# Two weight buffers and eleven ring slots in a two-layer hybrid block with product-key experts

## The edit

W shrinks from three buffers to two. The ring grows from ten slots to eleven. `LEAD`, which says how many tokens ahead of the one in work the requests go, rises from 8 to 9. The three `w_in` tiles of `KV1B` are loaded for themselves instead of being found in W, and the tiles of `KV1A` are released when `KV1A` has read them. A place in the ring that holds rows for the normalisation of layer 1 follows the new number of slots.

```diff
-SLOTS = 10
+SLOTS = 11
 QUERY_SLOTS = 8
...
-NW = 3
-LEAD = 8
+NW = 2
+LEAD = 9
...
-KV1B = Front(1, 1, UNITS_K + UNITS_V[1:2] + [UNITS_GKV[0], UNITS_GKV[2]], False, (1,), KV1A)
+KV1B = Front(1, 1, UNITS_K + UNITS_V[1:2] + [UNITS_GKV[0], UNITS_GKV[2]], False, (1,))
...
-            return ring[:, (0, 2)[l], :].rearrange("p (r d) -> p r d", r=2)
+            return ring[:, (0, 2 * TOK % SLOTS)[l], :].rearrange("p (r d) -> p r d", r=2)
...
-                if r.weights:
-                    return
-                last = a if r is not KV1A else at_of["front", KV1B]
                 for n, u in enumerate(r.units):
                     if n + 1 == len(r.units) or r.units[n + 1][1] != u[1]:
-                        wtile(a["unit"], last.at("unit", n + 1), w_in[r.l, u[1]])
+                        wtile(a["unit"], a.at("unit", n + 1), w_in[r.l, u[1]])
...
                 for n, (kind, tile, blk, dst) in enumerate(r.units):
-                    if r.weights:
-                        slot = front_slots[tile]
-                    elif not n or r.units[n - 1][1] != tile:
-                        slot = front_slots[tile] = arrived()
+                    if not n or r.units[n - 1][1] != tile:
+                        slot = arrived()
```

More of the change, by code:

```diff
@@ L67, with __init__ @@
 class Front:
-    def __init__(self, layer, stream, units, own, tiles=tuple(range(TT)), weights=None):
-        self.l, self.s, self.units, self.own, self.tiles, self.weights = layer, stream, units, own, tiles, weights
+    def __init__(self, layer, stream, units, own, tiles=tuple(range(TT))):
+        self.l, self.s, self.units, self.own, self.tiles = layer, stream, units, own, tiles
         self.t0, self.nt = tiles[0], len(tiles)
@@ L880, in norm_rows_made @@
                     row(at[q], cols[:, l, R_L1 + q * KD:R_L1 + (q + 1) * KD]).then_inc(lnrow_p, 1)
-            front_slots = {}
             def front(r):
```

## The program it belongs to

```python
for i in range(DEPTH):                                   # DEPTH = 2
    pc = modulate(xc, sh1_c, sc1_c) @ w_in[i] + b_in[i]   # context: projections
    pl = modulate(x, sh1_l, sc1_l) @ w_in[i] + b_in[i]    # latent: conv, attention, Fourier, GQA, gates
    ...
    mix = merge_branches(y_a, y_b, y_c, y_d, l_gate, w_branch_a[i], ..., w_out[i])
    x = layer_norm(DEEPNORM_ALPHA * x + g1_l * mix, ln1_g[i], ln1_b[i])
    ffn = peer_ffn(modulate(x, sh2_l, sc2_l), peer_wq[i], peer_k1[i], peer_k2[i], peer_u[i], peer_v[i])
    x = layer_norm(DEEPNORM_ALPHA * x + g2_l * ffn, ln2_g[i], ln2_b[i])
    if i < DEPTH - 1:
        ...                                              # the same for the context xc

def peer_ffn(u, wq, k1, k2, eu, ev):                      # per token: 8 heads x 16 experts of 16384
    ...
    h = gelu(einsum('thkd,td->thk', eu[eidx], xc))        # 128 gathered rows of u, then of v
    return einsum('thkd,thk->td', ev[eidx], g * h)
```

## Where the time went without the edit

| | before |
|---|---|
| time, median of 3 runs | 2991.45 us (2982.92 to 2992.35) |
| profiled execution: its time / its span | 2984.76 us / 2982.9 us |
| busy: TensorE / VectorE / ScalarE / GpSimd | 80% / 63% / 16% / 24% |
| DMA, read from memory | 1018.66 MB, 344 GB/s over the span |
| of all DMA: expert rows (queue q0) | 805.36 MB |
| chain that ended last | TensorE 52%, DMA 21%, VectorE 20% |

### Its profile

How to read it: one execution, slowest core, us unless ns; L and a number is a source line. 1 busy time by engine, 2 the same in 40 slices (tenths; PEclk the granted TensorE clock), 3 DMA queues, 4 the chain that set the end, 5 groups by cost and what they waited for, 6 DMA issues and landing times.

```text
span 2982.9 us, 34831 instructions
## 1 busy us (share of the span) xinstructions
PE 2376.2 (80%) x11960; PEld 1316.6 (44%) x11960; DVE 1882.3 (63%) x6191; ACT 469.6 (16%) x1139; POOL 726.0 (24%) x779
## 2 busy tenths in 40 slices
PE   7989997888999778678979978887797576766565
PEld 6878894444655445124545543332696111121111
DVE  2879987776555557857854455655457855555555
ACT  3151131233010111012010012221331000000000
POOL 0000003233223222332223223332002333333332
PEclk8999997788999889568989997765898556565656
DMA  8718858998999989888999999998445999999996
GB/s 317 267 61 323 314 209 328 382 403 335 405 383 416 400 321 364 341 333 353 379 395 420 421 402 398 405 395 353 181 145 228 379 362 413 403 370 418 409 401 279
DMA packets 155376, 1029.87 MB, mean 345 GB/s; under 512 B 19136, under 2 KB 29888, under 8 KB 34496
## 3 DMA queue, kind: packets, MB, share of 16 engines
q0 software_dynamic: 110592, 805.36, 66.8%
q1 hardware_dynamic: 31648, 209.70, 18.1%
q10 hardware_dynamic: 12960, 12.59, 1.3%
HBM read 1018.66 MB, written 8.91 MB: 344 GB/s over the span
## 4 chain that ended last, share of the span: by engine, by line
PE 52%; DMA 21%; DVE 20%; issue 3%; ACT 3%; POOL 1%; ACTq 0%; SPq 0%; DVEq 0%; POOLq 0%
DMA ring<-in_peer_uv,eT 19%; PE PS L1486 13%; DVE ring L2680 8%; PE PS L996 8%; PE PS L1470 6%; PE PS L917 5%; PE PS L1108 2%; PE PS L1023 2%; PE PS L1042 2%; PE PS L919 2%; POOL ring L807 1%; PE PS L1085 1%; PE PS L1216 1%; PE PS L874 1%; PE PS L1318 1%
## 5 line engine op out<-in xcount | busy, mean ns | idle before, releaser
L2680 DVE CUSTOM_DVE_ANT_0 ring<-ring,PS 128x512 f32<-128x512 f32 x1536 | 992.9, 685 | 771.2 <-PE PS L1470 587.2
L807 POOL DMA_INDIRECT ring<-in_peer_uv,eT x768 | 724.4, 943 | 2225.6 <-PE PS L1486 1367.5
L1470 PE MATMUL PS<-xr,onesb 3*128 3x512 bf16 x1536 | 508.7, 471 | 385.3 <-DVE hcol L2680 319.8
L1486 PE MATMUL PS<-ring,zcol 128*32 128x512 f32 x3072 | 563.5, 871 | 88.0 <-DVE zcol L2690 86.5
L1470 PEld LDWEIGHTS PS<-xr,onesb 3*128 3x128 bf16 x1536 | 103.0, 95 | 898.6 <-DVE hcol L2680 481.3
L1486 PEld LDWEIGHTS PS<-ring,zcol 128*32 128x32 f32 x3072 | 101.4, 140 | 362.8 <-issue 219.8
L996 PE MATMUL PS<-uT,W 128*128 128x256 f32 x1024 | 246.4, 389 | 0.0
L1985 ACT ACTIVATE ge<-hdot 128x4 f32<-128x4 f32 x192 | 39.5, 206 | 1218.4 <-DVE hdot L2685 1218.4
L996 PEld LDWEIGHTS PS<-uT,W 128*128 128x128 f32 x1024 | 191.6, 192 | 48.2 <-issue 23.3
L2060 DVE CUSTOM_DVE_ANT_0 ring<-ring 128x1024 f32<-128x1024 f32 x160 | 190.3, 1222 | 8.2 <-DMA ring<-in_w_rows 4.1
L917 PE MATMUL PS<-uT,W 128*128 128x256 f32 (+1 forms) x672 | 157.6, 388 | 7.8 <-ACT uT L1570 7.4
(11 more groups left out here) (358 smaller groups left out, 2298.3 us busy)
## 6 DMA issues: line engine op xcount, KB each, us to landing
ring<-in_w_rows SPq DMA_DIRECT2D x40, 1024.0 KB, 8.0
W<-in_w_in SPq DMA_DIRECT2D x30, 1024.0 KB, 9.6
W<-in_w_gate SPq DMA_DIRECT2D x16, 1408.0 KB, 7.5
W<-in_w_gate SPq DMA_DIRECT2D x16, 1280.0 KB, 7.8
W<-in_w_out SPq DMA_DIRECT2D x20, 1024.0 KB, 5.0
W<-in_w_gate SPq DMA_DIRECT2D x16, 1152.0 KB, 10.4
ring<-in_w_q SPq DMA_DIRECT2D x16, 1024.0 KB, 13.5
xr<-xrows ACTq DMA_DIRECT2D x768, 6.0 KB
```

Of the source, the lines that this page charges most:

```text
L807: pool.indirect_dma_start(ring[:, slot, :], None, (peer_uv0, peer_uv1)[b.l], bass.IndirectOffsetOnAxis(eT[:, f % 2, t:t + 1], 0)).then_inc ...
L1470: T.matmul(bank(x_banks[i]), onesb[p0:p0 + 3, 0:1].to_broadcast([3, P]), xr[p0:p0 + 3, g % 2, h * 512:(h + 1) * 512], start=True, stop=Tru ...
L1486: last = T.matmul(PS[k * NR:(k + 1) * NR, (6 + h) * 512:(7 + h) * 512], zcol[:, g % 2, k, NR - 1 - at:2 * NR - 1 - at], ring[:, slot, D + ...
L2680: V.tensor_tensor_reduce(out=u_half, in0=u_half, in1=bank(x_banks[2 * (q * TOK + n) + h]), scale=1.0, scalar=0.0, op0=ALU.mult, op1=ALU.ad ...
```

## Measured

The kernel now needs 1.0% more time.

The changed kernel takes 3021.11 us (median of 4 runs, 3010.08 to 3025.08) against 2988.68 us of the kernel before in the same comparison: ratio 1.0104, 95% interval 1.0072 to 1.0137. It is slower, by about 32 us. The profiled execution has a span of 3023.3 us.

What follows compares the result with a forecast made beforehand. With experts, transfer bandwidth was taken as the bound late in the kernel. Losses of 6 + 8 + 3 + 7 = 24 us less 12 gained made 2991 into 3003 us; the prediction was 3001 us, range 2976 to 3022.

Steps and rivals of the forecast that it cites:

- With experts beside, transfers are the bound, and one more slot moves no byte sooner; it gives 12 us, from cover at pauses of the release.: Tile changes and starts of turns: the slot gives 2.6 us of cover at four or five places, 12 us in all.
- A tile costs half of landing plus use: 6 us in the merge, 4 in the projection after it.: Layer 1, two buffers: merge tiles take 3.7 us against 2.8, losing 6 us; output projection tiles 4.7 against 4.0, losing 4.
- The first modulation tiles lose 3 us.: First ada tiles: perhaps 3 us lost by the same rule of half of landing plus use.
- The output projection of layer 0 loses 4 us.: Output projection in layer 0: as much lost as in layer 1, 4 us.
- The reload costs 7 us: Last keys' weights, 3 MB more: two tiles in the saturated stretch cost 5 us, the third after its buffer is read 2.
- No term at all for tiles in the stretches with experts.: Stretches woven with experts: the sum held no loss for tiles waiting at two buffers, apart from the last keys' weights.
- The strongest way to the other side: 500 to 1500 us: the slot fills about 100 us idle transfer time, a quarter returns, giving 2978 us; faster had 0.23.

## Review

### Why the prediction was right in its direction and short in its size

The prediction said slower, 3001 us with a range to 3022. Measured were 3021.11 us, 32 us over the kernel before and just inside the range. **The main cause of the slowdown is TensorE's wait for weight tiles at two buffers.** The idle time of its matmuls that such a transfer ended rose from 5.8 us to 31.1 us in the traces. With a free slot of the ring lent as third buffer in the three stretches that have no experts beside them (modulation weights, output projection of layer 0, merge and output projection of layer 1), and all else as changed, the kernel fell from 1.0104 to 1.0022 of the kernel before, from 3021 to 2995 us. With two buffers and ten slots it took 3032.4 us, with three buffers, ten slots and the same reload of the last keys' weights 2992.1 us.

Point by point:

- **With experts beside, transfers are the bound, and one more slot moves no byte sooner; it gives 12 us, from cover at pauses of the release.** The size was near: 16 us with two buffers (1.0158 with ten slots, 1.0104 with eleven) and 15.5 us with a third lent (1.0074 and 1.0022). VectorE's wait for expert rows fell from 184.7 to 166.1 us. Where each microsecond is gained was not isolated. The tail did run at a DMA share of 1.01 before and after, but it wasn't without gain: between 2400 and 2800 us of the kernel before, the three traces with eleven slots made up 3.4 to 3.8 us on it, and the three other traces with ten fell back by 0.2 to 1.7.
- **A tile costs half of landing plus use: 6 us in the merge, 4 in the projection after it.** The rule held. From its first matmul to its last the merge took 30.9 us in place of 22.3, 8.6 us more: its matmuls' waits for tiles rose by 6.3 us, and 8 of its 96 matmuls ran at about twice their time (772 ns at most, in place of 379), which made 2.2 us. The projection itself took 3.8 us more. Left out were that slower clock and the handover between the two: the first tile of the projection was asked for only when VectorE had read out the last merge tile but one, and landed 4.80 us later, so that TensorE stood idle for 2.9 us in place of 1.0. All together the traces have 14.4 us for the forecast 10, and the third buffer lent there alone gave 15 us (3006.1 us against 3021.1).
- **The first modulation tiles lose 3 us.** This is the term that was mis-sized most: the first projection started 9.5 us later (56.37 us, before 46.90), and this was gone when the third buffer was lent. The rule for a steady round does not cover a start. TensorE has other work until 16.3 us, and until then the kernel before had fetched three tiles and the changed one two. The queue works in order, so the context's tokens, which stand behind the third tile, were late as well: asked for at 17.8 us, before at 4.0. In these GB/s of the first 40 us, in slices of 1 us, the changed kernel's transfers stand still from 10 to 17 us; the kernel before moved the third tile and the context's tokens then:

```profile
GB/s 0 8 95 195 172 426 410 393 442 238 0 0 0 0 0 0 0 0 139 246 442 377 414 410 455 434 311 262 352 270 90 139 221 401 295 131 336 418 270 270
```

```profile
GB/s 0 7 92 256 131 319 418 377 418 434 410 422 406 426 270 86 4 106 131 426 410 410 442 418 410 434 434 410 295 262 385 356 190 61 274 414 408 420 438 459
```

  After that the matmuls waited 3.6 and 3.4 us for the third and fourth tile. The clock fell too: granted 0.50 from 28 to 46 us, the lower of its two levels (1.2 GHz), where the kernel before had 0.69 from 28 to 37, and the matmuls of the modulation took 13.5 us in place of 10.9. The latents' tokens stand in the queue behind the last modulation tile, which waits for a buffer; they were asked for at 39.55 us in place of 29.65, and the first projection waits for their normalisation. So the delay reached the projections through the order of the queue. What a transfer costs beside its bytes is a part of it: a tile of 1.05 MB that TensorE waited for landed in 4.65 us, and 1.05 MB at the 426 GB/s of a full slice is 2.5 us, so some 2 us are not bytes. The Trainium skill, page "DMA: Bandwidth & Descriptors", section "Anatomy of one DMA — SWDGE (gpsimd) path", puts a fixed cost of about 2 us on a transfer that GpSimd issues, most of it completion. This tile was issued by SyncE, which that section doesn't speak of; its 2 us are near that figure.
- **The output projection of layer 0 loses 4 us.** About right: 2.6 us in the trace, from 11.1 us behind at 360 us to 13.7 at 430.
- **The reload costs 7 us**, 5 of bytes and 2 of the third tile's wait. With three buffers it cost 0.0015 [-0.0004, 0.0034], 4.5 us, an interval from -1 to 10 us: it doesn't contradict the size, and doesn't test it closely. The third tile's wait comes with two buffers only. There a matmul waited 1.4 us for it, and the lag grew by 1.7.
- **No term at all for tiles in the stretches with experts.** This step failed. The sum took it that a tile has time enough to land while experts run beside it. From three buffers to two, with ten slots and the reload in both, the kernel went from 1.0015 to 1.0158 of the kernel before, 43 us. The three stretches without experts are 25 us of it by the times (1.0158 without the lent buffer, 1.0074 with it), or 28 if 15 us for the last back part are taken from the times and 13.4 for the early stretches from the traces. So 15 to 18 us lie elsewhere. Where is open. The longest wait for a tile there is at the first part of the last keys and values, whose uses are half as wide (128 columns) while a tile lands in 9.6 to 10.3 us. View of W in the changed kernel, 1800 to 1860 us, where the wait is listed once for the matmul and once for its weight load:

```profile
  DMA W<-in_w_in: 7.7, 2
...
  PEld PS L911: 4.0, 1
  PE PS L911: 3.7, 1
...
DMA to landing us min/median/max: 9.6/9.7/10.3
```

  That is 3.7 us of idle matmuls, but it can't be booked as a loss: the kernel with three buffers, ten slots and the last keys' weights loaded again, which has no such wait there, fell behind by 5.3 us over the same stretch (1800 to 1850 us of the kernel before), and the two kernels with two buffers and nothing lent by 7.1 and 4.1 us. At the last keys the 1.7 us named above come with two buffers only. The attention ahead of the last merge ran at a low clock in the trace that gives the 18 us, and that may be up to some 7 us of them. The rest no trace shows.

Together, by the times: 25 us of waits where no experts run, 18 us of two buffers elsewhere, 4.5 us for the reload, and 16 us back from the slot make 31.5 us; since each is a difference of the same ratios, they must add up to the measured 0.0104. The prediction had 17, 0, 7 and 12 for these. So its total is short by the start, by the lower clock and the handover in the last back part, and by the term that it lacked.

The strongest way to the other side was that the slot fills the idle transfer time between 500 and 1500 us, and a quarter of 100 us comes back. It isn't settled: with eleven slots the kernel was 0.8 us earlier at 1500 us than with ten in one pair of traces, and 10.5 us in the pair with a third buffer lent, while two executions of the same instructions were 15.7 us apart there. The whole 25 us came in neither.

### What to carry to other kernels

Count the buffers of a weight stream in the stretches where nothing else covers a landing, and count them at the ends too: before the first use, every buffer is a tile fetched for nothing, and what stands in the same queue behind a tile waits with it; and at a change from one kind of tile to the next the last buffer's release is the next one's request. The steady round, half of landing plus use for two buffers, gave 3.7 us a tile against 3.9 measured in the merge; the start (9.5 us for 3 forecast) and the handover (2 us) came on top. Don't take it that tiles are covered where other work runs beside them: two buffers cost 15 to 18 us more there, which was not forecast and not located. Before waits of two engine rows are added up, see whether they are the same idle time. A buffer that is wanted only for a few stretches need not be paid for all through: a slot of another pool that is idle at the time gave back 24.5 us of the loss and kept the slot's gain.

### What the runs showed of the hardware that was not expected

- The ring's eleventh slot shortened the kernel by 16 us though the tail's DMA share was 1.01 before. VectorE's waits for expert rows fell by 19 to 29 us, and in the tail itself, between 2400 and 2800 us, the traces with eleven slots made up 3.4 to 3.8 us on the kernel before.
- Two executions of the same instructions on the same data were 15.7 us apart by the middle of the kernel, while the medians of the two kernels (three buffers and ten slots, with the last keys' weights kept or loaded again) are 5 us apart. A step at one matmul, 5 to 7 us of late rows of x near 1106 us, is in every other trace here and not in that of the kernel before; comparing only the two traces would have booked it to the change.
- TensorE's granted clock in the attention ahead of the last merge was 0.57 and 0.60 in the traces of the two kernels with a third buffer lent in all three stretches, and 0.76 to 0.85 in the others. It cost those two some 7 us: from the attention to the end of the output projection they fell 9.0 and 9.5 us further behind the kernel before, the kernel with the buffer lent in the last back part only by 2.0. What set it apart there was not found.
